# Two weight loads issued ahead of the last quarter of x at the start of a decoder layer

## The chip, the core and the metric

The kernel runs on one core of a Trainium2 chip. The metric is the device time of one execution in microseconds (us), the median of several runs. Engines are named as in the profile: PE is the matrix engine (PEld its weight load), DVE the vector engine, ACT the scalar engine, POOL the general-purpose engine, SP the engine that here does nothing but issue transfers. SPq stands for SP's own instruction queue.

## The reference

One layer on x of shape 1024 tokens by 1024 features, all in float32. What matters here is its beginning:

```
mod = silu(c) @ w_ada + b_ada                  # c: 1024, w_ada: 1024 x 3072
shift, scale, gate = split(mod, 3)
h = rmsnorm(x, norm_w) * (1 + scale) + shift   # per feature
proj = h @ w_in                                # 1024 x 9736
...
x = x + gate * (merged @ w_out)
return rmsnorm(x, final_norm_w)
```

Behind the projection stand windowed attention, a chunked recurrent memory, two gated branches and an output projection. All of them come after everything that is told below.

## The kernel before

Each engine has an instruction list of its own, written out by hand, and the lists meet only at semaphores. An instruction that waits holds up everything behind it on its engine. There is no scheduler: the order in the file is the order on the engine.

**The front.** Tokens lie in eight blocks of 128 rows, two to a quarter of x. `load_x(n)` (L554) loads quarter n, 1 MB, into `x_in` and counts on `x_loaded[n]`. For each block ACT squares the rows and sums them (`square`, L1306), DVE adds a small constant (`mean_square`, L1769), POOL takes the power -1/2 (`root`, L758) and DVE scales the block by it (`norm_x`, L1773). PE then turns x so that features lie on partitions: a unit `turn_x(q)` (L941) makes four 128x128 transposes into one bank. Units 0 to 7 belong to the first four token blocks (quarters 0 and 1), units 8 to 15 to the last four (quarters 2 and 3). Unit 8 waits until all eight blocks are normalized. Four banks serve the units in turn, so from unit 4 on each waits until the unit four places before it has been copied out of its bank into `xnt`. Even units are copied by ACT (`evac_x`, L1310), odd ones by DVE (L1805).

**The modulation.** `load_mod(f)` (L562) loads the columns of `w_ada` for features 256f to 256f+255: one transfer of 1 MB for shift and one for scale, which count on the same semaphore. `mod_rows(f)` (L953) multiplies them with silu(c), 64 small matmuls. ACT copies the row out (`row_out`, L1317), PE turns it into columns (`turn_mod`, L965), DVE adds the biases (`scales`, L1811 to L1814), and ACT and DVE apply scale and shift to `xnt` (L1326, L1821). From this come `h_hi` and `h_lo`, two parts whose sum is h, and every product of the projection is three matmuls on such parts (L989 to L991 for the first eight products). Their weights are loaded by `load_early` (L572) and split into two parts by POOL (L783, L794).

**The order on the engines around the change.** PE: units 0 to 7 of `turn_x`, `mod_rows(0)`, unit 8, `turn_mod(0)`, units 9 to 15, then the products, between them `mod_rows(1)` to `mod_rows(3)`. ACT, behind the squares of blocks 0 to 5: copy of unit 0, square of block 6, copy of unit 2, square of block 7, copies of units 4 and 6, `row_out(0)`. DVE, from block 4 on: for each block n the small sum of block n+1, the scaling of block n, the copy of unit 2n-7. POOL: the eight roots, then the splits. SP issues all the transfers named here on one queue, in the order of the file; no wait stands between them. The lines of SP are

```
for n in range(4):
    load_x(n)
load_mod(0)
load_early(0, 0)
load_mod(1)
```

Of the kernel before, what the change touches and what calls it, by code (L numbers as in the profile page):

```python
# [152 lines left out]
def pair_columns(p):  # L153

    kind, t = FEATURE_PAIRS[p]
    if kind == "z":
        return (MZ + t * P, MO + t * P)
    if kind == "w":
        return (GA + P, GM + 7 * P)
    return tuple({"q": MQ, "k": MK, "a": GA, "m": GM}[kind] + (t + k) * P for k in range(2))  # L160


def side(p):

    return (p + NG) % 2
# [19 lines left out]
def build(nc, x, c, positions, w_ada, b_ada, norm_w, w_in, b_if, att_sinks, conv_q, conv_k,  # L185
          m_norm_w, w_att, w_m, w_out, final_norm_w, inv_freq, out, row_pack, merged_dram, sig_dram, qk_dram):
    with ExitStack() as ctx:
# [260 lines left out]
        def c_unit(kind, i, n):  # L448

            return unit("C", 0, 0, C_AT[kind, i, n])  # L450
# [101 lines left out]
        def _(sp):  # L552
            def load_x(n):
                sp.dma_start(x_in[:, 2 * n:2 * n + 2, :], x_v[:, 2 * n:2 * n + 2, :]).then_inc(x_loaded[n], 16)  # L554

            def load_mod(f):
                parts = 2 if f == PAIRS - 1 else 1
                for part in range(parts):
                    k = slice(part * KT // parts, (part + 1) * KT // parts)
                    for a in range(2):  # L560
                        src = w_ada_v[:, k, a * D + f * 2 * P:a * D + (f + 1) * 2 * P]
                        sp.dma_start(w_mod[f][a][:, k, :], src).then_inc(mod_loaded[f + part], 16)  # L562
# [5 lines left out]
            def load_early(tile, kh):  # L568
                k = slice(HK * kh, HK * (kh + 1))
                for p in range(2):  # L570
                    col = pair_columns(p)[tile]
                    sp.dma_start(raw[:, 2 * side(p) + tile, k, :], w_in_v[:, k, col:col + P]).then_inc((slot_loaded, rest_loaded)[kh][2 * side(p) + tile], 16)  # L572
# [14 lines left out]
                    after(sp, conv_silu, 2 * CONV_PAIRS.index(p) + f + 1)  # L587
                    sp.dma_start(qk_v[:, (KT if kind == "k" else 0) + t + f, :], conv[f][:, :]).then_inc(qk_stored[f], 16)

            for n in range(4):  # L590
                load_x(n)
            load_mod(0)
            load_early(0, 0)
            load_mod(1)
            load_early(1, 0)
# [121 lines left out]
            b, n = c_unit("mv", MH - 1, NB - 1)  # L717
# [27 lines left out]
        def _(pool):  # L745
# [91 lines left out]
            for _, _, s, k in B_TILES:  # L837
                split(s, use("B", s, k), loads("B", s, k + 1))
# [449 lines left out]
        def _(act):  # L1288
# [54 lines left out]
            def token_high(prod, part):  # L1343
                _, k, t = TOKENS[prod]
                act.wait_ge(t_summed, T_SUM_AT[prod, part] + 1)
                if prod == 4:
                    act.wait_ge(t_summed, T_SUM_AT[6, part] + 1)
                act.activation(token_part(t_hi, k, t, part), token_part(xnt, k, t, part), ACT.Copy).then_inc(t_hi_made, 1)
# [273 lines left out]
            for e, (kind, j, s, _) in enumerate(B_TILES):  # L1622
                if kind == "ga":
                    if e == 0:
                        y_high(0)
                    gate_unit(e, j, s, 0)
                    if e == 0:
                        y_high(1)
                    gate_unit(e, j, s, 1)
                else:  # L1630
                    store_mix(j)
# [852 lines left out]
```

## Time and profile before

| what | value |
|---|---|
| median of 3 runs | 1267.70 us (1267.63 to 1267.83) |
| the profiled execution, its own time | 1267.55 us |
| span of that execution, first to last instruction | 1265.5 us |
| PE busy | 1240.2 us, 98% of the span |
| DVE, ACT, POOL busy | 62%, 43%, 49% |
| first matmul of the projection (L989) | 27.47 us |

Times inside the profile count from the first instruction. An instruction's row gives its start, its duration, the engine, the line, and in brackets how long the engine had been idle before it and what ended that. A busy PE is read with care: matmuls overlap, and their ends are modelled.

### The profile page before, as it was taken

To read this page: it belongs to the slowest core of one execution; us is meant where nothing else is said; L and a number is where in the kernel's file an instruction comes from. 1 tells how busy PE (TensorE), PEld (TensorE's weight loads), DVE (VectorE), ACT (ScalarE), POOL (GpSimd) and SP (SyncE) were. 2 spreads that over 40 slices of the span, in tenths; PEclk is the share of its full clock that TensorE was granted. 3 is DMA by queue.
4 is the path that set the end of the run, shared out by engine and by line. 5 is a ranking of instruction groups with operands and counts; after the bars stand their busy time and mean duration, and the time that the engine had idled before them with its cause. 6 is when DMAs were issued, how large, how long until landed. Compare 5 with 4: busy or idle time off the path is not lost.

```text
span 1265.5 us, 19547 instructions
## 1 busy us (share of the span) xinstructions
PE 1240.2 (98%) x6837; PEld 1067.9 (84%) x6837; DVE 779.8 (62%) x1508; ACT 550.1 (43%) x1261; POOL 624.6 (49%) x782
## 2 busy tenths in 40 slices
PE   5999999999999999999999999999999999999997
PEld 4888888888888889889788897788999999888886
DVE  5697557666554425958759487511568877776345
ACT  5566455446635533565645556400333433311111
POOL 5488677676675644340612506743323423489420
PEclk9999999999999999999999999999999999999999
DMA  9624333233324135020200201242541430761602
GB/s 342 188 74 133 117 100 117 71 96 101 122 79 133 51 108 142 18 68 1 67 19 18 67 0 33 77 158 82 167 147 38 151 117 1 283 216 50 217 34 100
DMA packets 141146, 129.77 MB, mean 103 GB/s; under 512 B 13937, under 2 KB 119553, under 8 KB 141058
## 3 DMA queue, kind: packets, MB, share of 16 engines
q1 hardware_dynamic: 137072, 115.68, 28.8%
q10 hardware_dynamic: 3986, 12.94, 2.8%
q8 instruction: 52, 0.85, 0.3%
q14 instruction: 36, 0.29, 0.1%
HBM read 100.28 MB, written 28.33 MB: 102 GB/s over the span
## 4 chain that ended last, share of the span: by engine, by line
PE 95%; DMA 1%; ACT 1%; DVE 1%; issue 1%; SPq 0%; ACTq 0%; DVEq 0%
PE pp L888 17%; PE pp L890 16%; PE pp L889 16%; PE pp L1021 10%; PE pp L1023 10%; PE pp L1022 10%; PE pp L1101 2%; PE pp L1205 2%; DMA w_mod<-w_ada 1%; PE pp L1084 1%; PE pp L989 1%; PE pp L1085 1%; PE pp L991 1%; PE pp L990 1%; PE pp L1092 1%; PE pp L1197 1%
## 5 line engine op out<-in xcount | busy, mean ns | idle before, releaser
L794 POOL TENSOR_TENSOR op_lo<-raw,op_hi 128x256 fp32r<-128x256 f32 x226 | 214.4, 973 | 131.5 <-ACT op_hi L1356 129.6
L771 POOL TENSOR_TENSOR w_hi<-raw,ones 128x256 fp32r<-128x256 f32 x188 | 127.7, 710 | 284.1 <-DVEq L471 203.2
L775 POOL TENSOR_TENSOR w_lo<-raw,w_hi 128x256 fp32r<-128x256 f32 x188 | 144.5, 801 | 3.7
L1021 PE MATMUL pp<-t_hi,op_hi 128*128 128x512 f32 x336 | 130.7, 389 | 0.0
L1022 PE MATMUL pp<-t_lo,op_hi 128*128 128x512 f32 x336 | 130.7, 389 | 0.0
L1023 PE MATMUL pp<-t_hi,op_lo 128*128 128x512 f32 x336 | 130.7, 389 | 0.0
L888 PE MATMUL pp<-w_hi,h_hi 128*128 128x384 f32 (+2 forms) x384 | 125.4, 326 | 1.1 <-ACT v_tok L1546 1.1
L890 PE MATMUL pp<-w_hi,h_lo 128*128 128x384 f32 (+2 forms) x384 | 122.2, 318 | 0.0
L889 PE MATMUL pp<-w_lo,h_hi 128*128 128x384 f32 (+2 forms) x384 | 122.2, 318 | 0.0
L889 PE MATMUL pp<-y_lo,w_hi 128*128 128x512 f32 x256 | 99.6, 389 | 0.0
L1021 PE MATMUL pp<-h_hi,op_hi 128*128 128x512 f32 x252 | 98.2, 390 | 0.3 <-ACT sig_c L1367 0.3
L1023 PE MATMUL pp<-h_hi,op_lo 128*128 128x512 f32 x252 | 98.0, 389 | 0.0
L1022 PE MATMUL pp<-h_lo,op_hi 128*128 128x512 f32 x252 | 98.0, 389 | 0.0
L890 PE MATMUL pp<-y_hi,w_lo 128*128 128x512 f32 x248 | 96.5, 389 | 0.0
L888 PE MATMUL pp<-y_hi,w_hi 128*128 128x512 f32 x248 | 96.5, 389 | 0.0
L1356 ACT ACTIVATE op_hi<-raw 128x512 fp32r<-128x512 f32 x109 | 67.3, 623 | 57.7 <-PE pp L1023 33.4
L794 POOL TENSOR_TENSOR op_lo<-sum,op_hi 128x256 fp32r<-128x256 f32 x84 | 80.8, 984 | 1.4 <-ACT op_hi L1356 1.3
L1931 DVE SCALAR_TENSOR_TENSOR conv<-xpad,vecs,conv 128x1024 f32<-128x1024 f32 x48 | 80.7, 1681 | 0.3
L888 PEld LDWEIGHTS pp<-w_hi,h_hi 128*128 128x128 f32 x384 | 72.5, 189 | 6.9 <-issue 6.4
L1022 PEld LDWEIGHTS pp<-t_lo,op_hi 128*128 128x128 f32 x336 | 63.1, 188 | 13.2
L1023 PEld LDWEIGHTS pp<-t_hi,op_lo 128*128 128x128 f32 x336 | 63.1, 188 | 13.2
L1021 PEld LDWEIGHTS pp<-t_hi,op_hi 128*128 128x128 f32 x336 | 63.1, 188 | 12.9
(324 smaller groups left out, 3102.9 us busy)
## 6 DMA issues: line engine op xcount, KB each, us to landing
raw<-w_in SPq DMA_DIRECT2D x66, 512.0 KB, 4.8
sig_dram<-sig_c SPq DMA_DIRECT2D x44, 256.0 KB, 3.0
qk_dram<-conv SPq DMA_DIRECT2D x16, 512.0 KB, 3.1
w_mod<-w_ada SPq DMA_DIRECT2D x6, 1024.0 KB, 10.5
x_in<-x SPq DMA_DIRECT2D x4, 1024.0 KB, 9.9
raw<-w_in SPq DMA_DIRECT2D x16, 256.0 KB, 5.3
raw<-w_att SPq DMA_DIRECT2D x8, 512.0 KB, 3.7
merged_dram<-mix ACTq DMA_DIRECT2D x8, 512.0 KB, 2.6
```

The source lines that it names most:

```text
L771: ins = pool.tensor_tensor(hi[:, q, :], raw[:, s, q, :], one[:, q, :], ALU.mult)
L775: ins = pool.tensor_tensor(lo[:, q, :], raw[:, s, q, :], hi[:, q, :].bitcast(F32), ALU.subtract)
L794: ins = pool.tensor_tensor(op_lo[:, slot, k:k + 2, :], operand(p, prod)[:, k:k + 2, :], op_hi[:, slot, k:k + 2, :].bitcast(F32), ALU.subtract)
L888: pe.matmul(o, lh, rh, start=first, stop=False)
L889: pe.matmul(o, lh, rl, start=False, stop=False)
L890: return pe.matmul(o, ll, rh, start=False, stop=last)
L1021: pe.matmul(o, op_hi[:, slot, k, :], hi[:, kt, t], start=first and k == 0, stop=False, skip_group_check=True)
L1022: pe.matmul(o, op_hi[:, slot, k, :], lo[:, kt, t], start=False, stop=False, skip_group_check=True)
L1023: ins = pe.matmul(o, op_lo[:, slot, k, :], hi[:, kt, t], start=False, stop=k == HK - 1, skip_group_check=True)
L1101: ins = pe.matmul(pp[odd * HD:(odd + 1) * HD, 7, 0:2 * P], v_tok[:, m - 1 + old, :], prob_t[:, old, odd * 2 * P:(odd + 1) * 2 * P], start= ...
L1356: act.activation(op_hi[:, slot, :, :], operand(p, prod), ACT.Copy).then_inc(op_hi_made, 1)
L1931: dve.scalar_tensor_tensor(out=conv[f][:, :], in0=xpad[f][:, 1 + j:1 + j + S], scalar=vecs[:, col:col + 1], in1=conv[f][:, :], op0=ALU.mul ...
```

## The change

SP issues the fourth quarter of x behind the two transfers of `load_mod(0)` instead of ahead of them. Nothing else is different; the line numbers behind the place rise by one.

```diff
-            for n in range(4):
+            for n in range(3):
                 load_x(n)
             load_mod(0)
+            load_x(3)
             load_early(0, 0)
             load_mod(1)
             load_early(1, 0)
```

On SP, from the first transfer of the program on, this is how the list differs (`w_mod_0` and `w_mod_1` are the shift and scale weights, the last number of a name is a buffer; `raw` holds projection weights):

```order
-L554 DMA x_in<-x 128x2x1024 x4
+L554 DMA x_in<-x 128x2x1024 x3
 L562 DMA w_mod_0_58<-w_ada 128x8x256
 L562 DMA w_mod_1_59<-w_ada 128x8x256
+L554 DMA x_in<-x 128x2x1024
 L572 DMA raw<-w_in 128x4x128 x2
 L562 DMA w_mod_0_60<-w_ada 128x8x256
```

One quarter of x moved past two transfers of 1 MB each; everything from the first `raw` on keeps its place, with the same transfers ahead of it as before.

On ACT, behind the squares of blocks 0 to 3 (`x_loaded3` counts the fourth quarter of x, `x_turned` the units of `turn_x`, `mod_rows_full` the modulation rows):

```order
L1306 ACTIVATE pp,x_ssq<-x_in 128x1024 [waits x_squared,x_loaded2] x2
L1310 ACTIVATE xnt<-pp 128x512 [waits x_turned]
L1306 ACTIVATE pp,x_ssq<-x_in 128x1024 [waits x_squared,x_loaded3]
L1310 ACTIVATE xnt<-pp 128x512 [waits x_turned]
L1306 ACTIVATE pp,x_ssq<-x_in 128x1024 [waits x_squared,x_loaded3]
L1310 ACTIVATE xnt<-pp 128x512 [waits x_turned] x2
L1317 ACTIVATE mod_row<-pp 97x128 [waits consts_zeroed,mod_rows_full]
```

This list is the same before and after the change; only the moment at which `x_loaded3` is counted can move.

## Rows read from the trace of the kernel before

**Rows 1.** The page: PE's share, PE busy in 40 slices, the chain's engines.

```profile
PE 1240.2 (98%) x6837; PEld 1067.9 (84%) x6837; DVE 779.8 (62%) x1508; ACT 550.1 (43%) x1261; POOL 624.6 (49%) x782
...
PE   5999999999999999999999999999999999999997
...
PE 95%; DMA 1%; ACT 1%; DVE 1%; issue 1%; SPq 0%; ACTq 0%; DVEq 0%
```

**Rows 2.** Waits of PE, whole span: total us, times, longest us.

```profile
PE pp L941 <- DVE x_in L1773: 2.8, 1, 2.8
...
PE pp L888 <- ACT v_tok L1546: 1.1, 1, 1.1
PE pp L953 <- DMA w_mod<-w_ada: 0.8, 1, 0.8
```

**Rows 3.** SP's issues (start, us) and, below each, its us to landing.

```profile
1.83 0.54 SPq L554 DMA_DIRECT2D x_in<-x  x1
...
x_in<-x SPq DMA_DIRECT2D x1, 1024.0 KB, 10.9
...
2.41 0.84 SPq L554 DMA_DIRECT2D x_in<-x  x1
...
x_in<-x SPq DMA_DIRECT2D x1, 1024.0 KB, 12.8
...
3.86 7.69 SPq L562 DMA_DIRECT2D w_mod<-w_ada  x1
...
w_mod<-w_ada SPq DMA_DIRECT2D x1, 1024.0 KB, 16.7
```

**Rows 4.** Timeline of ACT: squares of blocks 4 and 6, copies of units 0 and 2.

```profile
12.79 1.03 ACT L1306 ACTIVATE pp<-x_in 128x1024 f32<-128x1024 f32 x1
...
15.99 0.60 ACT L1310 ACTIVATE xnt<-pp 128x512 f32<-128x512 f32 x1 [0.81 <-PE pp L941]
16.49 1.02 ACT L1306 ACTIVATE pp<-x_in 128x1024 f32<-128x1024 f32 x1
...
17.70 0.60 ACT L1310 ACTIVATE xnt<-pp 128x512 f32<-128x512 f32 x1
```

**Rows 5.** Timeline of DVE: the copy of unit 3, the scaling of block 7.

```profile
18.39 0.68 DVE L1805 COPY xnt<-pp 128x512 f32<-128x512 f32 x1
...
20.70 0.74 DVE L1773 TENSOR_SCALAR x_in<-x_in,x_rstd 128x1024 f32<-128x1024 f32 x1
```

**Rows 6.** Timeline of PE: units 5, 7, 7 without its first, modulation rows, unit 8, second product.

```profile
18.42 0.60 PE L941 MATMUL pp<-ident,x_in 128*128 128x128 f32 x4
...
19.29 0.60 PE L941 MATMUL pp<-ident,x_in 128*128 128x128 f32 x4
...
19.40 0.49 PE L941 MATMUL pp<-ident,x_in 128*128 128x128 f32 x3
...
20.73 1.93 PE L953 MATMUL pp<-w_mod,silu_c 128*1 128x128 f32 x64 [0.84 <-DMA w_mod<-w_ada]
...
22.59 0.66 PE L941 MATMUL pp<-ident,x_in 128*128 128x128 f32 x4
...
28.97 0.39 PE L989 MATMUL pp<-h_hi,op_hi 128*128 128x512 f32 x1
```

**Rows 7.** Timeline of POOL: the root of block 7, then the first splits.

```profile
19.60 0.99 POOL L758 TENSOR_TENSOR x_rstd<-x_ssq,neg_half 128x1 f32<-128x1 f32 x1 [0.72 <-DVE x_ssq L1769]
21.40 1.19 POOL L783 TENSOR_TENSOR op_hi<-raw,ones 128x256 fp32r<-128x256 f32 x2 [0.81 <-DMA raw<-w_in]
...
25.48 1.87 POOL L794 TENSOR_TENSOR op_lo<-raw,op_hi 128x256 fp32r<-128x256 f32 x2
```

**Rows 8.** Stretches: us, busy (count) of PE, PEld, DVE, ACT, POOL, PE clock, DMA, GB/s.

```profile
14.80:17.40 2.60, 2.56 (x12) 2.56 (x13) 1.37 (x3) 1.79 (x4) 1.39 (x2) 1.00 1.08 385
...
1258.60:1263.40 4.80, 0.17 (x2) 0.00 (x0) 2.56 (x9) 1.62 (x6) 0.00 (x0) 1.00 0.24 97
1263.50:1265.40 1.90, 0.00 (x0) 0.00 (x0) 0.00 (x0) 0.00 (x0) 0.00 (x0) 0.50 0.57 219
```

## The prediction

> **What bounds the kernel now.** I read the page first. PE is busy for 98% of the span, in every slice but the first at nine tenths or more, and 95% of the chain that ended last is PE [rows 1]. So a microsecond that PE loses or gains at the front moves the end by a microsecond, unless a later wait of PE gives it back. The list of PE's waits is the second view: behind the front the longest is 1.1 us, on ACT, and ACT is itself fed by PE there [rows 2]. I count on no give-back. In the front, PE waits 2.8 us for the first normalized x and 0.8 us for the modulation weights [rows 2]. The second is the wait that this change can shorten. The timelines of SP, ACT, DVE and PE between 12 and 29 us then tell what else hangs on the transfers.
>
> The modulation rows start on PE at 20.73, held 0.84 us by the weights [rows 6]. Issue plus time to landing gives 1.83 + 10.9 = 12.73 for the third quarter of x, 2.41 + 12.8 = 15.21 for the fourth and 3.86 + 16.7 = 20.56 for the second half of the weights [rows 3]. The transfer engines are busy without a pause (share 1.08, 385 GB/s [rows 8]), and things land in the order of their issue: 2.48 us for a quarter of x, 5.35 us for the pair of weights.
>
> **The change, part by part.** Removed or added work: none. The same bytes move, so the pair of weights is promised for 12.73 + 5.35 = 18.08, and the fourth quarter for 18.08 + 2.48 = 20.56, which is 5.35 us later than now. Every transfer behind these three has the same bytes ahead of it as before, and I leave its landing alone. SP needs 7.69 us to issue the second half of the weights [rows 3]; the fourth quarter, now behind it on SP, gets issued by about 3.86 + 7.69 = 11.55, still 6.5 us before its turn comes at 18.08. So that queue costs nothing. ACT's own transfers stand on another queue and are not passed.
>
> *What waits for the fourth quarter.* On ACT the square of block 6 starts at 16.49, right behind the copy of unit 0 [rows 4]. The data had been there since 15.21, so 1.28 us of the 5.35 are slack. Block 4 started at 12.79, 0.06 after its landing at 12.73 [rows 3, 4], so the square will start at 20.56 + 0.06 = 20.62. That is 4.13 us later than now, and all that stands behind it in ACT's list moves by as much: the copy of unit 2 from 17.70 to 21.83, ending at 22.43 [rows 4].
>
> *Path one, through the banks.* Unit 6 needs the copy of unit 2, unit 7 that of unit 3. DVE copies unit 3 behind the small sum of block 6 and ends at 18.39 + 0.68 = 19.07 [rows 5]; it moves to 23.20. Transposes start 0.11 us apart (four end 0.60 after the first began, three 0.49 [rows 6]). With 0.05 us for the signal, unit 7 runs from 23.25, and the modulation rows, which now find their weights, start at 23.25 + 4 x 0.11 = 23.69. In place of 20.73 that is 2.96 us later. The rows take PE 22.59 - 20.73 = 1.86 us to the next unit [rows 6], which would be free to begin at 25.55.
>
> *Path two, through the normalization.* Unit 8 waits for block 7. DVE ends its scaling at 20.70 + 0.74 = 21.44 [rows 5], behind the root that POOL begins at 19.60 [rows 7], all driven by ACT's squares. It moves to 25.57, and unit 8 begins at 25.57 + 0.06 = 25.63 instead of 22.59: **3.04 us later**. This path ends last, by 0.08 us over path one.
>
> *What gives way to hide it.* Before, unit 8 had 1.15 us to spare after block 7 and the modulation rows 1.0 us after unit 7 (they could have begun at 19.29 + 0.44 = 19.73 [rows 6]). Both spares are used up in the 3.04, and the 0.84 us of waiting for weights is gone, as meant; what is late next is x itself. On POOL the splits begin behind the last root, at 19.60 + 0.99 + 4.13 = 24.72 instead of 21.40, 3.32 us later [rows 7]. The second operand, ready at 27.35 [rows 7], is then ready at 30.67, and the product that needs it begins at 28.97 [rows 6] + 3.04 = 32.01. Covered, by 1.3 us; if that cover went, the cost would be the excess alone.
>
> Sum: + 3.04 us on the profiled execution, 1267.55 to 1270.59. That execution lies 0.15 us under the median of the runs, so the forecast is 1270.74, said as **1270.7 us**.
>
> *Bounds.* The one number that no row shows is the landing of a quarter of x behind weights. From below, it would land where it does now, at 15.21, were the order of issue not the order of service; from above, I add the 0.8 us by which the queue may be stretched, which is the size of the wait on weights as it stands. I take 20.56, since two landings in a row fit the order of issue. Each 0.1 us of landing is 0.1 us of the end down to the point where the paths stop binding.
>
> Ordered landing is what the rows show, but the Trainium skill, DMA: Bandwidth & Descriptors, section Queues, rings and completion order, says that completion is not first in, first out per issuing engine. By that rule the fourth quarter might count early, and the time would be the first rival's; the three landings above disagree with it at this size.
>
> **The rivals.** *One: x overtakes.* The fourth quarter is served beside the weights and lands early, while the weights land near 18.1. The point from which it decides is a landing at 20.56 - 3.04 = 17.5: before it the change gains. With a landing at the old 15.2, the modulation rows begin at 19.73 in place of 20.73, the end comes 1.0 us earlier, 1266.7. For it speaks that the traffic is shared out over 16 transfer engines, each with its own work; against it, that the landings kept the order of issue at 12.7, 15.2 and 20.6. In between, a landing of 17.5 to 20.0 costs 0 to 2.5 us.
>
> *Two: PE turns slow as well.* From 14.80 to 17.40 PE makes 12 transposes in 2.56 us [rows 8], 0.21 apart, and later 0.11 apart: I read that as a clock of 1.2 GHz that rose to 2.4, though the column of the granted clock reads 1.00 all the while. In the changed kernel PE stands idle from the end of unit 5, 18.42 + 0.60 = 19.02 [rows 6], to unit 6 at about 22.48, 3.5 us. If the clock falls there, unit 7 takes 0.4 us more, the modulation rows up to 1.86 more, and unit 8 with the turn of the row some 0.3: with path one's 2.96, 5.5 us in all, 1273.2. Against it: at the end of the program PE did next to nothing from 1258.6 to 1263.4 with the clock still granted in full, and only after 1263.5 was it half [rows 8].
>
> The rise came while PE did nothing but transposes. The Trainium skill, TensorE: Matmul & The Clock Gate, Part 4: PE-mode transpose, states that transposes do not bring the full clock about; by it PE would be slow in any case at unit 7, and 1273.2 the time. The spacing of 0.11 us at 19.3 speaks against the rule here.
>
> *Three: nothing moves.* The second half of x has enough room, or a later stage gives the time back. Time 1267.7. Against it: the room is 1.15 us where 4.1 are needed, and no wait behind the front is longer than 1.1.
>
> **How the numbers follow.** About 0.2% (2.5 us, so 1265.2 and 1270.2) is what a measurement of this kernel can tell from no change. Forecast 0.80, of which 0.05 lies at less than 2.5 us because the landing comes before 20.0; rival one 0.08, all of it within the bound, as its gain is 1.0 us at most; rival two 0.07; rival three 0.04; 0.01 is left for a gain that I cannot name. Faster 0.01, within 0.17 (0.05 + 0.08 + 0.04), slower 0.82 (0.75 + 0.07). The range goes from 1269.7, a landing 1.0 us early, to 1271.7, a landing 0.8 us late and the 0.2 us by which the runs of before differ; the three rivals stay outside it.
>
> **What would show it.** In the changed profile the two weight transfers land near 18.1 and the fourth quarter near 20.6; ACT's square of block 6 begins near 20.6 with a wait on x named before it; PE's wait for weights is gone, and a wait of some 3.5 us on ACT's copy stands before unit 6; the modulation rows begin at about 23.7, unit 8 at 25.6, the first product at 30.5. Behind it everything has its old length. I am wrong if the fourth quarter lands before 20.0, if transposes or modulation rows run at half pace after the wait, or if a shift of 3 us at 31 us is smaller at the end.

## The result, and the profile after

| | us |
|---|---|
| changed kernel, median of 6 runs | 1272.76 (1271.90 to 1273.63) |
| kernel before, median of 6 runs in the same comparison | 1267.76 (1267.40 to 1269.03) |
| ratio, 95% interval | 1.0037 (1.0027 to 1.0047), or 4.7 us slower (3.4 to 6.0) |
| profiled execution of the change, own time and span | 1272.43, 1270.4 |

The direction is the forecast one. The size is not: 1270.7 was forecast, with 1271.7 at the upper end of the range, and all six runs lie above that. The profiled executions are 1272.43 - 1267.55 = 4.88 us apart, and I look for these.

The transfers first. These are rows of the changed kernel's issues on SP (start, duration), each with the us from issue to landing below it, as in [rows 3]:

```profile
3.20 5.90 SPq L562 DMA_DIRECT2D w_mod<-w_ada  x1
...
w_mod<-w_ada SPq DMA_DIRECT2D x1, 1024.0 KB, 14.8
...
9.15 3.57 SPq L554 DMA_DIRECT2D x_in<-x  x1
...
x_in<-x SPq DMA_DIRECT2D x1, 1024.0 KB, 11.4
```

The weights are complete at 3.20 + 14.8 = 18.0 and the fourth quarter of x at 9.15 + 11.4 = 20.55. I had worked out 18.08 and 20.56. For these transfers, service in the order of issue holds.

Then ACT in the changed kernel, against [rows 4]: the copy of unit 0, the square of block 6, the copy of unit 2.

```profile
15.91 0.60 ACT L1311 ACTIVATE xnt<-pp 128x512 f32<-128x512 f32 x1 [0.81 <-PE pp L942]
20.53 1.03 ACT L1307 ACTIVATE pp<-x_in 128x1024 f32<-128x1024 f32 x1 [4.03 <-DMA x_in<-x]
...
21.59 0.58 ACT L1311 ACTIVATE xnt<-pp 128x512 f32<-128x512 f32 x1
```

ACT stands still for 4.03 us, with x named as what it waits for, and the copy of unit 2 stands behind that wait. The forecast for the square was 20.62, for the copy 21.83; the copy came 0.24 earlier than that.

DVE in the changed kernel, against [rows 5]:

```profile
22.45 0.68 DVE L1806 COPY xnt<-pp 128x512 f32<-128x512 f32 x1
...
24.57 1.02 DVE L1774 TENSOR_SCALAR x_in<-x_in,x_rstd 128x1024 f32<-128x1024 f32 x1
```

The copy of unit 3 ends at 23.13 (forecast 23.20), the scaling of block 7 at 25.59 (forecast 25.57). So far the sum stands at its ends, to 0.1 us; the scaling gets there by another way, beginning 0.26 earlier than the sum has it (24.57 for 24.83) and taking 1.02 us in place of 0.74 [rows 5].

PE in the changed kernel, against [rows 6]: units 0 to 5, units 6 and 7, the modulation rows, unit 8.

```profile
14.76 5.38 PE L942 MATMUL pp<-ident,x_in 128*128 128x128 f32 x24 [2.62 <-DVE x_in L1774]
22.22 0.66 PE L942 MATMUL pp<-ident,x_in 128*128 128x128 f32 x4 [2.08 <-ACT xnt L1311]
23.18 0.89 PE L942 MATMUL pp<-ident,x_in 128*128 128x128 f32 x4 [0.31 <-DVE xnt L1806]
24.00 3.31 PE L954 MATMUL pp<-w_mod,silu_c 128*1 128x128 f32 x64
27.24 0.66 PE L942 MATMUL pp<-ident,x_in 128*128 128x128 f32 x4
```

The wait for weights is gone, and unit 7 begins at 23.18 (forecast 23.25). PE's pause before unit 6 is 2.08 us and not 3.5: the 24 transposes of units 0 to 5 took 5.38 us, 0.22 apart to the end (the column of the granted clock reads 1.00 there, as it does for the slow ones in [rows 8]), and so lasted to 20.14 in place of 19.02. Behind unit 7 the sum breaks: the modulation rows take 3.31 us where they took 1.93 [rows 6], and unit 8 begins at 27.24, not at 25.63. That is 4.65 us later than before, and nearly all of the 4.88. Why the rows are slow stands in the stretches of the changed kernel (columns as in [rows 8]; the number ahead of the transfer share is the granted clock, 1.00 for 2.4 GHz and 0.50 for 1.2 GHz):

```profile
20.10:23.40 3.30, 0.91 (x7) 0.64 (x7) 1.58 (x5) 2.87 (x6) 0.99 (x1) 1.00 1.11 372
23.50:26.80 3.30, 3.30 (x60) 2.10 (x61) 2.69 (x4) 0.68 (x2) 3.22 (x4) 0.50 1.09 383
27.00:31.50 4.50, 3.45 (x38) 2.70 (x30) 3.35 (x8) 3.39 (x7) 4.42 (x7) 1.00 1.11 372
```

PE was busy for 0.91 us of the 3.30 that ended at 23.4. Then its clock is at 1.2 GHz from 23.5 to 26.8, which holds most of unit 7 and of the modulation rows, and back at 2.4 behind that. My rival two had this, with a chance of 0.07.

### The profile page after: what moved, and what is told of

Same layout as the page of the kernel before. It is cut to its first block, busy times and chain, and to the rows that moved or that the text cites. A ratio compares the mean times of both kernels' runs of the same rounds, so it can differ in the third digit from the quotient of the medians.

```text
span 1270.4 us, 19547 instructions
## 1 busy us (share of the span) xinstructions
PE 1243.3 (98%) x6837; PEld 1069.7 (84%) x6837; DVE 778.4 (61%) x1508; ACT 549.7 (43%) x1261; POOL 625.9 (49%) x782
## 4 chain that ended last, share of the span: by engine, by line
PE 95%; DVE 1%; ACT 1%; DMA 1%; issue 1%; SPq 1%; ACTq 0%; DVEq 0%
PE pp L889 17%; PE pp L891 16%; PE pp L890 16%; PE pp L1022 10%; PE pp L1024 10%; PE pp L1023 10%; PE pp L1102 2%; PE pp L1206 2%; PE pp L1085 1%; PE pp L990 1%; PE pp L1086 1%; PE pp L992 1%; PE pp L991 1%; PE pp L1093 1%; PE pp L1198 1%; DMA x_in<-x 1%
```

## The experiments

Three questions were open: whether the rest beyond 3 us is the clock, whether the two paths of the forecast are what they were said to be, and whether the front can be made better than before. The comparisons with before are made in each set anew, because its median moved between 1267.65 and 1268.22 from set to set.

**Spare transposes in the pause.** PE gets work while it awaits x, in a bank that nobody reads then.

```diff
-            for q in range(NB):
+            for q in range(6):
+                turn_x(q)
+            pe.wait_ge(vecs_ready, 1)
+            for _ in range(22):
+                pe.transpose(bank(2)[:, 0:P], ident[:, :], ident[:, :])
+            for q in range(6, NB):
                 turn_x(q)
```

> The changed kernel with 22 spare transposes of the identity between units 5 and 6 of turn_x, into a bank that nobody reads then; they fill PE's pause while x is awaited. Theory A (about 3.0 us is x landing late, the rest of the loss of 5.0 us is PE's clock falling in that pause): the modulation rows take 1.9 us again in place of 3.3, unit 8 begins near 25.7, and the time is 1270.4 to 1271.0, 3 us over before. Theory B (the rest has another cause, such as POOL's later splits or later transfers): the rows may get faster, but the time stays at 1272 or more. Theory C (the lateness itself is hidden and the clock is the whole loss): 1267.7 to 1268.5.

Measured: 1271.05 against 1268.22 in 11 runs, ratio 1.0021 (1.0012 to 1.0030), by the ratio 2.7 us over before. PE's timeline of this run, and its stretch:

```profile
19.47 2.56 PE L1031 MATMUL pp<-ident 128*128 128x128 f32 x22
22.21 0.66 PE L942 MATMUL pp<-ident,x_in 128*128 128x128 f32 x4 [0.18 <-ACT xnt L1316]
23.17 0.66 PE L942 MATMUL pp<-ident,x_in 128*128 128x128 f32 x4 [0.31 <-DVE xnt L1811]
23.76 1.93 PE L954 MATMUL pp<-w_mod,silu_c 128*1 128x128 f32 x64
25.63 0.66 PE L942 MATMUL pp<-ident,x_in 128*128 128x128 f32 x4
```

```profile
23.50:26.80 3.30, 3.30 (x79) 2.79 (x77) 2.99 (x7) 1.42 (x4) 3.22 (x4) 1.00 1.09 382
```

The same late x, the same start of units 6 and 7, and now the clock stays, the rows take 1.93 us and unit 8 begins at 25.63, the forecast's number. The profiled execution takes 1270.37, 2.82 over that of before. Theory A is what this shows: adding work to PE makes the changed kernel faster. B and C fall: the lateness is not hidden, and no other cause holds the time at 1272.

**The copies ahead of the late squares.** On ACT the copy of unit 2 moves ahead of the square of block 6; on DVE the copy of unit 3 moves ahead of the small sum of block 6. Path one is then free of x's last quarter.

```diff
             evac_x(0)
+            evac_x(2)
             square(6)
-            evac_x(2)
...
             for n in range(2, NB):
+                if n == 5:
+                    evac_x(3)
...
-                if n >= 4:
+                if n >= 4 and n != 5:
                     evac_x(2 * n - 7)
```

> The changed kernel with ACT's copy of unit 2 ahead of the square of block 6, and DVE's copy of unit 3 ahead of the small sum of block 6, so that units 6 and 7 and the modulation rows wait for nothing of the fourth quarter of x. Theory A, by its path two (unit 8 waits for the scaling of block 7): the modulation rows begin at 18 to 20, unit 8 still not before 25.5, so 1270.7 with the clock kept and up to 1272.5 without. Rival (path one, through the banks, is what holds the front, and block 7 has room): unit 8 begins at 22 to 23.5 and the time is 1267 to 1268.5.

Measured: 1271.88 against 1268.22, ratio 1.0028 (1.0018 to 1.0038). PE in this run, and its stretch:

```profile
20.90 1.93 PE L954 MATMUL pp<-w_mod,silu_c 128*1 128x128 f32 x64
25.85 0.82 PE L942 MATMUL pp<-ident,x_in 128*128 128x128 f32 x4 [3.02 <-DVE x_in L1774]
```

```profile
26.30:29.50 3.20, 3.20 (x17) 3.20 (x16) 2.33 (x7) 2.26 (x4) 3.08 (x5) 0.50 1.13 370
```

The rows are done early, yet unit 8 still begins only at 25.85, after 3.02 us of waiting for block 7. Path two alone carries the lateness, and the rival to it falls. The rows began at 20.90, later than the 18 to 20 that I had written, since units 0 to 7 began 0.43 us later and took 5.70 us where they took 5.05 in the profile of before. These are the two rows, this run's first:

```profile
15.27 5.70 PE L942 MATMUL pp<-ident,x_in 128*128 128x128 f32 x32 [2.84 <-DVE x_in L1774]
```

```profile
14.84 5.05 PE L941 MATMUL pp<-ident,x_in 128*128 128x128 f32 x32 [2.77 <-DVE x_in L1773]
```

PE's pause has moved behind the rows, and the clock falls behind it, in the transposes.

**Both together.** The copies as above, and 24 spares between the rows and unit 8:

```diff
             mod_rows(0, 1)
+            pe.wait_ge(vecs_ready, 1)
+            for _ in range(24):
+                pe.transpose(bank(2)[:, 0:P], ident[:, :], ident[:, :])
```

> The changed kernel with the two copies moved up as in the run on the copies, and 24 spare transposes of the identity between the modulation rows and unit 8, where PE then pauses. Only path two is left, with PE kept at work. Theory A: unit 8 begins at 25.6 to 25.8 as with the copies alone, but its transposes and those behind it run at the fast spacing, 0.11 us, and the time is the 3.0 us over before that the run with the spares alone showed, 1270.8 to 1271.3. If the loss beside the late x is no matter of PE's clock, the time stays at that of the copies alone, 1271.9.

Measured: 1270.41 against 1267.70, ratio 1.0023 (1.0013 to 1.0032), by the ratio 2.9 us over before. The median is 0.4 us under the range that I had written, which was reckoned from a set in which before took 0.5 us more.

```profile
22.47 2.84 PE L1033 MATMUL pp<-ident 128*128 128x128 f32 x24
25.41 0.66 PE L942 MATMUL pp<-ident,x_in 128*128 128x128 f32 x4
```

Unit 8 begins 0.2 earlier than I had said, and takes 0.66 in place of 0.82. With path two alone and the clock kept the loss is, within the intervals, the same as with both paths and the clock kept. So 2.7 to 2.9 us are the late x, by whichever path.

**The change once more,** unaltered, in the same set as the run before this:

> The changed kernel as it is, for a second profile and for a comparison on the same chip. Theory A: the pause of PE before unit 6 is there again with the square of block 6 at 20.5, and the clock falls somewhere between unit 5 and the first products, not at the same instant as in the first profile; 1272 to 1273.5, 1.2 to 2 us over the run with both the copies and the spares. If the fall of the clock in the first profile was a single event, the modulation rows take 1.9 us here and the time is 1271.

Measured: 1272.43, 2.0 us over both together by the medians and 1.4 by the ratios to before, which here is 1.0034 (1.0022 to 1.0047). Its rows on PE and its stretch:

```profile
22.45 0.76 PE L942 MATMUL pp<-ident,x_in 128*128 128x128 f32 x4 [2.53 <-ACT xnt L1311]
23.41 1.11 PE L942 MATMUL pp<-ident,x_in 128*128 128x128 f32 x4 [0.21 <-DVE xnt L1806]
24.46 2.79 PE L954 MATMUL pp<-w_mod,silu_c 128*1 128x128 f32 x64
27.18 0.66 PE L942 MATMUL pp<-ident,x_in 128*128 128x128 f32 x4
```

```profile
23.50:26.80 3.30, 3.30 (x60) 2.33 (x64) 2.91 (x5) 0.91 (x2) 3.02 (x4) 0.58 1.09 381
```

The fall comes in this execution as well. Here it caught unit 7 more (1.11 us, against 0.89) and the rows less (2.79, against 3.31). That the instant differs, and with it the share of the rows that runs slow, fits the spread of the change's runs. The mean granted clock of each run, profiled or not, points the same way: it is 0.996 to 0.998 in the twelve runs of the change, and 0.998 or 0.999 in the 22 runs of the two versions whose spares fill the pause.

**Half the change.** In the kernel before, the fourth quarter of x goes between the two weight transfers.

```diff
-            for n in range(4):
+            for n in range(3):
                 load_x(n)
-            load_mod(0)
+            for a in range(2):
+                sp.dma_start(w_mod[0][a][:, :, :], w_ada_v[:, :, a * D:a * D + 2 * P]).then_inc(mod_loaded[0], 16)
+                if a == 0:
+                    load_x(3)
```

> The kernel before with the fourth quarter of x issued between the two transfers of the first modulation weights: half the change. It lands near 17.9 and the weights near 20.6. Theory A (ACT has 1.28 us of room, then unit 8 has 1.15 us): ACT's square of block 6 begins 1.45 later, unit 8 only 0.3 to 0.4 later, time 1267.9 to 1268.3. Rival (the loss goes with the lateness, half of it for half the move): 1270.2.

Measured: 1268.63 against 1268.22, ratio 1.0002 (0.9993 to 1.0011). ACT's square of block 6, then PE's modulation rows and unit 8:

```profile
18.00 1.03 ACT L1309 ACTIVATE pp<-x_in 128x1024 f32<-128x1024 f32 x1 [1.30 <-DMA x_in<-x]
```

```profile
21.23 1.93 PE L956 MATMUL pp<-w_mod,silu_c 128*1 128x128 f32 x64
23.11 0.65 PE L944 MATMUL pp<-ident,x_in 128*128 128x128 f32 x4
```

Here the square is 1.51 later than before and unit 8 only 0.52, a little more than the 0.3 to 0.4 that I had written. The interval excludes the 2.5 us of a loss in proportion; it does not tell the 0.4 us of the medians from nothing. From here to the run with the spares, where the square begins at 20.52, x is another 2.52 us late and unit 8 (25.63) another 2.52 us. Lateness of x is free up to the room in front of unit 8 and, in these two steps, costs its full length beyond.

**The weights in two halves.** Can the wait be shortened without touching x? The order of before stays, the first weights come in two halves of the contraction, each with its own semaphore (the second on one that is otherwise counted once at the end, where the wait is raised from 16 to 48).

```diff
-                parts = 2 if f == PAIRS - 1 else 1
+                parts = 2 if f in (0, PAIRS - 1) else 1
...
-                pe.wait_ge(mod_loaded[f + part if f == PAIRS - 1 else f], 32)
+                pe.wait_ge(fin_loaded if f == 0 and part else mod_loaded[f + part if f == PAIRS - 1 else f], 32)
```

> The kernel before with its order of x kept and the first modulation weights loaded in two halves of the contraction, features 0 to 511 of c first, each half waited for by its own 32 matmuls. The first half of the rows runs while the second half is on its way. If the weights bound the front before, as its 0.84 us wait says, the rows end 0.9 us earlier, unit 8 begins near 21.7 (block 7 allows 21.5), time 1266.7 to 1266.9. If something else takes the wait's place: 1267.5 to 1267.8.

Measured: 1268.22, before 1268.22, ratio 1.0002 (0.9993 to 1.0011). No gain. PE in the profiled execution:

```profile
14.97 5.48 PE L941 MATMUL pp<-ident,x_in 128*128 128x128 f32 x32 [2.50 <-DVE x_in L1773]
...
20.38 1.93 PE L953 MATMUL pp<-w_mod,silu_c 128*1 128x128 f32 x64
```

The first half could be used from about 18, but units 0 to 7 held PE until 20.4. They took 5.48 us, with the transposes at the slow spacing for more than half of it. Two further runs tried to raise the clock earlier.

**The halves with 12 spares ahead of unit 0.**

```diff
+            for _ in range(12):
+                pe.transpose(bank(7)[:, 0:P], ident[:, :], ident[:, :])
             for q in range(NB):
                 turn_x(q)
```

> The kernel before with the first modulation weights in two halves, as in the run on the halves, and 12 spare transposes ahead of unit 0, in the 2.8 us in which PE waits for the first normalized x. The run on the halves began its rows at 20.4 because units 0 to 7 took 5.48 us, more than half of it at the slow spacing. If the clock rises earlier through the spares, units 0 to 7 end by 19.6, the first half of the rows begins there and unit 8 at 21.6 to 21.8: 0.8 to 1.0 us under before, 1267.2 where before takes 1268.1. If the clock does not follow transposes at all, as the halves alone.

Measured: 1267.07 against 1267.70, ratio 0.9992 (0.9983 to 1.0001): 0.6 us at the median, but not told from no change. The expected mechanism did not show: in the profiled execution units 0 to 7 took 5.66 us.

```profile
14.96 5.66 PE L941 MATMUL pp<-ident,x_in 128*128 128x128 f32 x32 [0.73 <-DVE x_in L1775]
```

**The halves with 66 spares,** 50 from PE's first instruction on and 16 ahead of unit 0:

```diff
             pe.wait_ge(consts_ready, 1)
+            for _ in range(50):
+                pe.transpose(bank(7)[:, 0:P], ident[:, :], ident[:, :])
             pe.wait_ge(pos_converted, 2)
...
+            for _ in range(16):
+                pe.transpose(bank(7)[:, 0:P], ident[:, :], ident[:, :])
             for q in range(NB):
                 turn_x(q)
```

> The kernel before with the first modulation weights in two halves and 66 spare transposes of the identity: 50 from PE's first instruction on, where it waits for the positions until 10 us, and 16 ahead of unit 0. The 12 spares alone left the clock low until 19.0. Theory A (work on PE, transposes too, brings the clock up, and it stays while PE is kept at work): transposes are 0.11 apart from unit 0 on, units 0 to 7 end by 19.6, the modulation rows begin there, unit 8 at 21.6 to 21.7, first product at 26.6; 0.9 us under before. If the clock rises no earlier: as the 12 spares, 0.6 under at most and units 0 to 7 in over 5 us.

Measured: 1267.52 against 1267.65, ratio 0.9998 (0.9989 to 1.0007). PE in this run, then a row of its waits, then POOL:

```profile
14.92 3.52 PE L943 MATMUL pp<-ident,x_in 128*128 128x128 f32 x28 [1.20 <-DVE x_in L1777]
...
19.33 1.05 PE L955 MATMUL pp<-w_mod,silu_c 128*1 128x128 f32 x32
20.73 1.05 PE L955 MATMUL pp<-w_mod,silu_c 128*1 128x128 f32 x32 [0.34 <-DMA w_mod<-w_ada]
21.71 0.66 PE L943 MATMUL pp<-ident,x_in 128*128 128x128 f32 x4
```

```profile
PE pp L991 <- POOL op_lo L794: 0.9, 1, 0.9
```

```profile
22.43 1.19 POOL L783 TENSOR_TENSOR op_hi<-raw,ones 128x256 fp32r<-128x256 f32 x2 [2.42 <-DMA raw<-w_in]
...
27.30 1.69 POOL L794 TENSOR_TENSOR op_lo<-raw,op_hi 128x256 fp32r<-128x256 f32 x2
```

On PE all of it came about: units 0 to 7 fast, the first half of the rows at 19.33, unit 8 at 21.71, 0.88 ahead of before. And the gain is taken back at once by a wait that was not there: PE waits 0.9 us for POOL's second operand, done at 28.99. POOL began its splits at 22.43, when its weights had landed, where it began at 21.40 before [rows 7]. I had not expected these weights to land later; the last three profiles below return to it. Even with POOL's times of before, 27.35 for the second operand [rows 7], the room behind a front that is 0.9 us earlier would be 28.97 - 0.9 - 27.35 = 0.7 us.

**The 66 spares alone,** on the weights in one piece, with the two insertions of the last diff:

> The same 66 spares on the kernel before with its weights in one piece. Theory A: units 0 to 7 end earlier, but the modulation rows still wait for the weights until 20.7, with a longer wait on them, and unit 8 begins at 22.6; the time is that of before's lowest runs, 1267.3 to 1267.7, its runs above 1268.5 are gone. If the spares themselves cost something (a transfer or an engine is disturbed), over 1268.

Measured: 1268.24 (1267.33 to 1269.90) against 1267.65, ratio 1.0003 (0.9994 to 1.0012). The profiled execution takes 1269.24, and its rows wait 2.92 us for weights:

```profile
22.07 1.93 PE L955 MATMUL pp<-w_mod,silu_c 128*1 128x128 f32 x64 [2.92 <-DMA w_mod<-w_ada]
```

```profile
w_mod<-w_ada SPq DMA_DIRECT2D x1, 1024.0 KB, 18.1
```

The second half of the modulation weights took 18.1 us to land, where it took 16.7 in the profile of before [rows 3]. I had expected runs above 1268.5 to vanish; they did not. In this one the transfer took 1.4 us longer and unit 8 began at 23.93, 1.34 later than before; the other runs of this set over 1268.5 have no profile.

**Both kernels with 66 spares, and the kernel before, once more.** Are the late landings chance, or do the spares bring them? One profiled execution each.

> The halves with 66 spares once more, one look. In its first profile the first projection weights landed a microsecond later than in any run without the 66 spares, and POOL began its splits at 22.4 in place of 21.4. If the 66 spares bring the late landing with them, POOL begins at 22.2 or later here too, and PE waits for POOL's second operand. If it was chance, POOL begins near 21.5, that wait is 0.3 us or less, and the first product begins near 26.5.

> The 66 spares alone once more, one look. If the spares bring the late landing with them, the modulation rows begin at 21.5 or later, with over 2 us of waiting for weights. If it was chance, they begin at 20.6 to 20.8 after 1.6 to 2 us of waiting, unit 8 at 22.6, and the time is 1267.3 to 1267.8.

> The kernel before once more, one look. Modulation rows at 20.7 and POOL's first split at 21.4 as in its first profile if late landings come with the spares; by chance they could be late here as well, then the time is over 1268.5.

POOL's first split in the halves with 66 spares, in the 66 spares alone and in the kernel before, in this order, one fence each:

```profile
22.75 1.18 POOL L783 TENSOR_TENSOR op_hi<-raw,ones 128x256 fp32r<-128x256 f32 x2 [2.26 <-DMA raw<-w_in]
```

```profile
22.48 1.19 POOL L783 TENSOR_TENSOR op_hi<-raw,ones 128x256 fp32r<-128x256 f32 x2 [2.32 <-DMA raw<-w_in]
```

```profile
21.34 1.18 POOL L783 TENSOR_TENSOR op_hi<-raw,ones 128x256 fp32r<-128x256 f32 x2 [0.80 <-DMA raw<-w_in]
```

The late projection weights go with the 66 spares: 22.4 to 22.8 in all four profiles that have them, 21.3 to 21.7 in the other four that keep x's order. That the spares delay a transfer, and by what way, is not shown. The late modulation weights need not come with them: in the second profile of the spares alone the rows begin at 20.68, after 1.15 us of waiting, less than the 1.6 to 2 that I had written. The times are single ones, 1268.70, 1267.56 and 1267.35, and rank nothing. The clock was not the same either. In both new profiles with 66 spares it fell once more ahead of unit 0: PE worked 1.07 us from 9.4 to 12.5 in the one and 0.54 us from 9.0 to 11.8 in the other, and in each the granted clock was 0.50 from just behind that on (12.6 to 15.9, 11.9 to 15.2). There the 16 spares took 2.99 and 3.49 us, where they took 1.91 in the first profile of either version. Two more rows, PE in this second profile of the kernel before, against [rows 6]:

```profile
14.79 5.85 PE L941 MATMUL pp<-ident,x_in 128*128 128x128 f32 x32 [2.54 <-DVE x_in L1773]
20.67 1.93 PE L953 MATMUL pp<-w_mod,silu_c 128*1 128x128 f32 x64
```

Here units 0 to 7 last until the weights are there, and the rows wait for nothing. The 0.84 us of waiting from which the change starts is not in every execution.

No version was found that beats the kernel before beyond its interval.

## Why the prediction was wrong

Point by point, by its own steps:

- *PE bounds, and a loss at the front reaches the end.* Right. Unit 8 is 4.65 us later, the profiled execution 4.88; with the spares 3.04 and 2.82. (In [rows 1] the last slice reads 7, so it is not only the first that lies under nine tenths; nothing hangs on it.)
- *Landings in the order of issue, 18.08 and 20.56.* Right, 18.0 and 20.55. The doubt that the Trainium skill raised, DMA: Bandwidth & Descriptors, section Queues, rings and completion order, did not come true for transfers of 1 MB on one queue.
- *ACT's list, 4.13 us.* Right for the square of block 6, at 20.53 and 4.04 later. What stands behind it moved a little less: the copy of unit 2 by 3.89.
- *Path two decides with 3.04 us, path one 0.08 behind it.* Right with the clock kept: unit 8 begins at 25.63 in the run with the spares. That this fits to the hundredth is luck: DVE's scaling of block 7 began a quarter of a microsecond earlier than the sum has it, and took 1.02 us in place of 0.74 (POOL's first split begins at 24.43 in the changed kernel, just ahead of it; whether that is the reason is not shown). The run with the copies shows path two at work alone.
- *Two spares used up, nothing else on the path.* Right for POOL: its second operand is named in no wait of the change.
- *The modulation rows take 1.86 us.* **This is the step that failed.** I carried a duration measured at 2.4 GHz into a place behind a pause that the change itself makes. From their start to that of unit 8 the rows took 24.00 to 27.24, 3.24 us, and they began 0.31 later than the forecast, as unit 7 ran slow as well. The bounds called the landing of x the one number that no row shows; this duration was another. Path one so ends last, and unit 8 comes 1.6 us later than forecast. Rival two had that, priced at 5.5 us and 1273.2; measured were 4.7, as the clock fell when unit 7 was under way and rose before the rows were done.
- *The reason against rival two, and its pause.* The reason failed with it. I took the end of the program, where the clock was still in full after 4.8 us of next to no work [rows 8], for a bound on how soon it falls. In the changed kernel it fell while PE had done 0.91 us of work in the 3.30 before. One late fall does not bound an earlier one, and a chance of 0.07 was far too small: both profiles of the change show the fall, and two runs in which PE works through the pause lose 1.4 to 2 us less. The pause was mis-sized, too: it was 2.08 us in one profile and 2.53 in the other, not 3.5, because the sum took the end of unit 5 from before, where the transposes came to the fast spacing from about 17.4 on; why they came to it later in the change is not shown.
- *Transposes and the clock.* The statement of the Trainium skill, TensorE: Matmul & The Clock Gate, Part 4: PE-mode transpose, that transposes do not bring up the full clock is not borne out: in the run with the halves and 66 spares, with hardly anything but transposes before it, units 0 to 6 ran at the fast spacing from 14.92 on (28 transposes in 3.52 us). I was right to go against that rule, and wrong to take its failing as a comfort: that transposes raise the clock says nothing of what a pause does.

Settled by the runs: late x costs 2.7 to 2.9 us of the 4.7, through the wait of unit 8 for block 7; 1.4 to 2 us more come from the clock. Left open: what decides the instant of the fall, and so how the loss varies between executions.

## What to carry to other kernels

Issuing a transfer earlier in a queue that is already full makes another one later by its length (here x's quarter by 5.34 us, 15.21 to 20.55, for the two weights); before the swap, follow the one that is put back through every in-order list behind it, and compare its room with that of the one that is put forward (here 1.15 us at unit 8 against a wait of 0.84 that a second profile of the same kernel did not have). Where a change makes PE pause, price the work behind the pause at both clock levels before giving it a duration from the profile. And a wait that ends last by 0.84 us can have the next one less than a microsecond behind it: measure what is second before spending on the first.

## What the runs showed of the hardware that was not expected

- PE's granted clock went to 0.50 in the stretch from 23.5 to 26.8 after 0.91 us of work in 3.30, while at the end of the kernel before it was still 1.00 after 4.8 us with almost none.
- 22 spare transposes in the pause, 2.56 us of work without any use, went with a profiled execution of 1270.37 in place of 1272.43.
- The second half of the first weights took 16.7 us to land in one execution and 18.1 in another with the same issue order (and 66 spares), whose unit 8 was 1.3 us later.
- 66 spare transposes, which issue no transfer, came with a landing of the first projection weights that is about a microsecond later, in four profiles of four; why is not shown.
